# Every second weight piece in two transfers of half the partitions each

## The chip, the cores and the metric

The kernel runs on all 8 cores of one Trainium2 chip. Each core runs the same program on its own share of the tokens and reads its own copy of the weights; the cores exchange nothing. The time of a run is the device time of its slowest core, in microseconds (us), and the time of a kernel is the median of its runs.

## The reference, cut to what matters

One decoder layer of width 2048 works on 512 prompt tokens and 8 sample requests of 8 tokens, all in 32-bit floats:

```
xn = rmsnorm(x) * g1
z  = xn @ w_in                      # conv group, q, k, v, output gate, input and forget gates
y_conv = rmsnorm(b * conv3(c * xt)) # short gated convolution
h      = mlstm(q, k, v, gates)      # matrix memory, 4 heads, exact per-token recurrence
x = x + concat(y_conv, sigmoid(o) * rmsnorm(h)) @ w_out
hn = rmsnorm(x) * g2
x = x + (silu(hn @ w_gate) * (hn @ w_up)) @ w_down      # 2048 -> 5632 -> 2048
y = rmsnorm(x) * gf
```

A core computes 64 prompt rows and one sample request, 72 rows in all, and for the recurrence also the keys of all 512 prompt tokens. Nearly all bytes that it moves are weights.

## The kernel before

**Pieces.** The weights lie in memory as pieces of 128 partitions by 1024 floats (two blocks of 128 rows by 512 columns side by side). A piece is 4 KB on each partition, 512 KB in all. `STREAM` lists all 392 of them in the order in which they are used: 48 pieces of the `w_mix` array and 48 of `w_conv` (the input projection), 32 of `w_out`, 176 of `w_ffn` (gate and up) and 88 of `w_down`.

**The way of a piece.** SyncE (SP) issues one transfer for each piece, in the order of `STREAM`, from memory into a buffer `raw` (`load_weights`, L402). ScalarE (ACT) copies it, rounded to the matmul's format, into `whi` (L875). VectorE (DVE) writes the difference `raw - whi` over the same buffer as `wlo` (L1171). TensorE (PE) multiplies each half of the piece with the two parts of the activations in three matmuls (L482, L483, L484; L540 to L542 for the keys): six matmuls of 512 columns for a piece.

**What holds a transfer back.** Before SP issues piece `n` it waits until the matmuls that read the last content of its buffer are done (`before[n]`, L398), and until ACT has rounded piece `n - 36` (`FLIGHT`, L400). SP has no other work until the output is stored, but it takes everything in order: a wait of one piece holds back all later ones. Each piece in flight counts up a semaphore of its own, one of 36 in turn (`w_in`), by 16 when its transfer has landed, and ACT waits on that count before it rounds the piece (L874). So a piece can be used only when all of its transfer is there.

**Other transfers.** The tokens (`xr`, `vraw`, `xo`) go over SP's queue at the start, and the final norm's gain `gf` in the middle (L416). `gf` and `xo` have 72 partitions, with 8 KB on each; the index rows (`index_s`) are one row of memory read for 128 partitions over ACT's queue, and `gf` is one row of memory read for 72.

Of the kernel before, what the change touches and what calls it, by code (L numbers as in the profile page):

```python
# [26 lines left out]
P = 128  # L27
# [72 lines left out]
LOOK = 4  # L100
AHEAD = 6
FLIGHT = 36


FIRST_USES = [("xo0", 1), ("xo1", 2), ("xo2", 3), ("tr0", 0), ("tr1", 0)]
# [26 lines left out]
WIDE += [("num8", h) for h in HEADS8] + [("memory8", h) for h in HEADS8]  # L132
WIDE += [("th", 0), ("th", 1)] + [("tx", n) for n in range(CH)]
WIDE_AT = {x: n for n, x in enumerate(WIDE)}


def released(n):
# [7 lines left out]
def trunk(nc):  # L145
# [15 lines left out]
    with ExitStack() as ctx:  # L161
# [4 lines left out]
        def place(name, shape, where=None, dt=F32):  # L166
            where = top if where is None else where
            off = where[0]
            where[0] += 4 * int(np.prod(shape[1:])) + 31 & ~31
            assert base + where[0] <= nc.sbuf_usable_end, (name, where[0])  # L170
            return nc.alloc_sbuf_tensor_at(name, shape, dt, offset=base + off)
# [65 lines left out]
        rows, tail, m8 = place("rows_s", [5, 2 * TL + 3 * TS]), place("tail", [P, NG, 2 * HALO]), place("m8", [H, 1])  # L237
# [45 lines left out]
        first_ring, raws, los = [], [], []  # L283
# [12 lines left out]
        places = [(n - R1, j, [], always) for j, n in enumerate(range(R1))]  # L296
        mixed_by = lambda q: [("wide", WIDE_AT["mixx", 2 * q + 1] + 1)]
        at_mix = lambda q: SLOT_OF["v0", 2 * q] - 1
# [5 lines left out]
        for start, end, highs, key, told, until in (  # L304
# [5 lines left out]
                (D2, D3, 0, SLOT_OF["v0", 4], [("conv_lo", 1)], always),  # L310
                (A0, W0, 2, LAST["x1"], [("wide", WIDE_AT["score", ST // 2 - 1] + 1)], SLOT_OF["v0", 3] - 1),
                (W0, W0 + 2 * PIECE, 0, LAST["b1"], [("sm", ST)], LAST["g0"]),
# [5 lines left out]
                (Y0, I1, 2, LAST["v1"], [("use", USE["v23"] + 1)], always),  # L318
                (I0, Y0, 0, LAST["out0"] - 3, [("wide", WIDE_AT["th", 1] + 1)], always),
                (D3, M1, 0, LAST["out0"] - 3, [("wide", WIDE_AT["th", 1] + 1)], always),  # L320
                (D0, D2, 0, LAST["out3"], [("use", USE["out3"] + 1)], always)):
# [10 lines left out]
        def deal(pieces, places):  # L332

            place_of, told_of = {}, {}
            for n in pieces:
                places = sorted((x for x in places if n <= x[3]), key=lambda x: x[0])
                _, place_of[n], told_of[n], until = places.pop(0)
                places.append((n, place_of[n], [released(n)], until))
            return place_of, told_of

        at_of, before = deal(range(len(STREAM)), places)
# [9 lines left out]
        bank = lambda use: ps[:, USE_BANK[use], :]  # L351
        wide = lambda *key: ps[:, 4 + WIDE_AT[key] % 4, :]
        S8 = slice(TL, T)
# [4 lines left out]
            "const_in", "ident_in", "vec_in", "index_in", "xo_in", "halo_in", "gf_in", "state_in"))  # L358
        w_in = [sem(f"w_in{j}") for j in range(FLIGHT)]

# [29 lines left out]
        @block.sync  # L390
        def _(sp):
            arrays = {f"out{n}": w_out[n] for n in range(CH)} | {f"down{n}": w_down[n] for n in range(CH)}
            arrays |= {f"g{f}": w_ffn[2 * f] for f in range(FCH)} | {f"u{f}": w_ffn[2 * f + 1] for f in range(FCH)}
            arrays |= {c: w_mix[i] for i, c in enumerate(MIX_CHUNKS)} | {c: w_conv[i] for i, c in enumerate(CONV_CHUNKS)}

            def load_weights(n):
                for what, count in before[n]:
                    sp.wait_ge(counter[what], count)  # L398
                if n >= FLIGHT:
                    sp.wait_ge(hi_ok, n - FLIGHT + 1)  # L400
                chunk, j = STREAM[n]
                sp.dma_start(raws[at_of[n]][:].rearrange("p k c -> p (k c)"), arrays[chunk][j]).then_inc(w_in[n % FLIGHT], 16)  # L402

            sp.dma_start(xo[0:T, :], x_own).then_inc(xo_in, 16)
            sp.dma_start(xo[T:TH, :], x_slots[OWN0 - HALO:OWN0, :]).then_inc(halo_in, 16)

            def load_tokens(q):
                sp.dma_start(xr[:, q], x_slots.rearrange("(t p) d -> p t d", p=P)[:, :, q * XQ:(q + 1) * XQ]).then_inc(x_in[q], 16)
                sp.dma_start(vraw[:, q * 4:(q + 1) * 4, :], kvg_d[:, q * 4:(q + 1) * 4, DK:KVG]).then_inc(vg_in[q], 16)

            for n in range(len(STREAM)):
                if STREAM[n][0] == "k" and STREAM[n][1] % 2 == 0:
                    load_tokens(STREAM[n][1] // 2)
                if n == SLOT_OF["g3", 0]:
                    sp.wait_ge(use_ready, USE["g0"] + 1)
                    sp.dma_start(gf[:], gf_d.to_broadcast([T, D])).then_inc(gf_in, 16)  # L416
                load_weights(n)
            for n, done, count in ((0, y_act, 1), (CH - 1, y_ok, 1), (1, y_ok, 2), (2, y_act, 2)):
                sp.wait_ge(done, count)
                c = slice(n * N, (n + 1) * N)  # L420
                sp.dma_start(y_d[:, c], yg[:, c]).then_inc(y_stored, 16)
            sp.wait_ge(y_stored, 16 * CH)

        @block.gpsimd
        def _(pool):
# [18 lines left out]
            for j in range(KT // 2):  # L444
                pool.wait_ge(wide_ready, WIDE_AT["mixx", j] + 1)
                if j >= YK // 2:
# [418 lines left out]
        def _(act):  # L865
            split = [0]

            def ahead(n):

                while split[0] < len(STREAM) and split[0] <= n:  # L870
                    piece = split[0]
                    for what, count in hi_before[piece]:
                        act.wait_ge(counter[what], count)
                    act.wait_ge(w_in[piece % FLIGHT], 16 * (piece // FLIGHT + 1))  # L874
                    act.activation(hi_of[piece][:], raws[at_of[piece]][:], ACT.Copy).then_inc(hi_ok, 1)  # L875
                    split[0] += 1

# [13 lines left out]
            for b in range(3):  # L891
                act.wait_ge(xof_ok, b + 1)
                k = slice(b * XB, min((b + 1) * XB, KT))
# [27 lines left out]

            turned_high(0)
            ahead(0)
            values_high(0)
            turned_high(1)
# [28 lines left out]
            for j in range(PIECES):  # L954
                first = SLOT_OF["k", j]
                ahead(first + 4)
                if j and j % 2 == 0:
                    key_chunk_end(WITH_KEYS[j * GROUP - 1][0])
                if j == PIECES - 1:
                    break  # L960
                if j % 2:
                    values_high(2 * j + 2)
                ahead(first + (6 if j else 4))
                turned_high(2 * j + 2)
                ahead(first + (7 if j else 5))
                turned_high(2 * j + 3)
                ahead(first + 7)
                if j == 0:
                    square_own(0)
                    square_own(1)  # L970
                if j == 1:
                    act.wait_ge(mso_ok, 1)
                    act.activation(ro[:], mso[:], ACT.Sqrt).then_inc(ro_ok, 1)
                    act.dma_start(consts[:, P:], consts_d[:, P:]).then_inc(const_in, 16)
                    act.dma_start(index[:].rearrange("p a s -> p (a s)"), index_d.to_broadcast([P, 2 * SEQ])).then_inc(index_in, 16)
                if j in (2, 3):
                    square(2 * j - 4, 2 * j - 4, 0)
                    square(2 * j - 3, 2 * j - 3, 0)
                if j == PIECES - 2:
                    for t in range(ST):  # L980
                        square(ST + t, t, 1)
# [128 lines left out]
            for n in range(CH):  # L1110
# [5 lines left out]
                c = slice(n * N, (n + 1) * N)  # L1116
# [28 lines left out]
            for n in range(CH):  # L1145
                ahead(LAST[f"down{n}"] + AHEAD)
                act.wait_ge(x2_ok, n + 1)
                c = slice(n * N, (n + 1) * N)
# [6 lines left out]
            for n in (0, 2):  # L1155
                c = slice(n * N, (n + 1) * N)
# [601 lines left out]
```

## Time and profile before

| | |
|---|---|
| median of 3 runs | 761.68 us (759.97 to 821.64) |
| the profiled execution, its time | 765.69 us |
| its span, first to last instruction, slowest core (1) | 764.1 us |
| spans of the 8 cores | 758.5 to 764.1 us |
| busy on core 1: PE, DVE, ACT, POOL | 695.7, 564.9, 476.8, 37.8 us |
| moved by DMA on core 1 | 215.59 MB, mean 282 GB/s |

All rows are of core 1. A busy PE isn't a PE at its peak, since matmuls overlap in the profile. "DMA share" is the mean busy share of the core's 16 DMA engines; it can pass 1.00 by a little, because a packet counts in the stretch in which it starts. A wait's row has the total, the number of times and the longest. SPq stands for the time that SP spends on issuing transfers, which isn't counted as busy.

### The profile page before, as it was taken

How to read it: one execution, taken by the hardware profiler on the slowest of the kernel's cores; microseconds unless marked ns; L12 is line 12 of the kernel's file. 1: busy time of each engine (PE TensorE's matmuls, PEld its weight loads, DVE VectorE, ACT ScalarE, POOL GpSimd, SP SyncE). 2: the span in 40 equal slices, each digit the busy share in tenths (PEclk: the TensorE clock that was granted, in tenths of full speed). 3: DMA queues.
4: the chain of work that ended last, by engine and by line, in shares of the span. 5: the costliest groups of instructions: out<-in, count | busy, mean ns of one | idle time of the engine just before them, and what ended most of it. 6: DMA issues, size and time to landing. Idle time of an engine off the chain costs nothing.

```text
span 764.1 us, 11807 instructions; the slowest of 8 cores (758.5 to 764.1 us)
## 1 busy us (share of the span) xinstructions
PE 695.7 (91%) x3198; PEld 446.2 (58%) x3198; DVE 564.9 (74%) x671; ACT 476.8 (62%) x557; POOL 37.8 (5%) x81
## 2 busy tenths in 40 slices
PE   2999999899889997998999998899989969998985
PEld 2776677556578874555666655455545536664543
DVE  2774546588587676897999788778778859878775
ACT  3655645655354758576877666667676758666674
POOL 0009000000022300000000000000000000000000
PEclk9999999999999999999999999999999989999998
DMA  8987854676978899899999999999999999999991
GB/s 240 322 271 234 250 152 121 200 229 174 286 228 231 264 317 334 246 312 332 330 286 339 334 314 337 325 325 336 315 335 319 338 329 324 327 320 335 324 304 46
DMA packets 62405, 215.59 MB, mean 282 GB/s; under 512 B 6868, under 2 KB 9172, under 8 KB 62196
## 3 DMA queue, kind: packets, MB, share of 16 engines
q1 hardware_dynamic: 61180, 212.64, 87.3%
q10 hardware_dynamic: 1162, 2.19, 1.0%
q8 instruction: 29, 0.48, 0.2%
q14 instruction: 34, 0.28, 0.2%
HBM read 213.61 MB, written 1.20 MB: 281 GB/s over the span
## 4 chain that ended last, share of the span: by engine, by line
PE 52%; DMA 20%; SPq 13%; DVE 6%; issue 5%; ACT 3%; ACTq 0%; DVEq 0%
DMA raw<-w_ffn 13%; SPq L402 12%; PE ps L482 11%; PE ps L483 11%; PE ps L484 11%; DMA raw<-w_down 5%; PE ps L457 4%; DVE wlo L1171 3%; PE ps L540 3%; PE ps L541 2%; PE ps L542 2%; DMA raw<-w_mix 2%; ACT whi L875 2%; PE ps L746 1%; PE ps L748 1%
## 5 line engine op out<-in xcount | busy, mean ns | idle before, releaser
L1171 DVE TENSOR_TENSOR wlo<-raw,whi 128x1024 fp32r<-128x1024 f32 x392 | 464.7, 1223 | 104.9 <-ACT whi L875 94.8
L875 ACT ACTIVATE whi<-raw 128x1024 fp32r<-128x1024 f32 x392 | 401.6, 1055 | 138.5 <-DMA raw<-w_ffn 59.9
L482 PE MATMUL ps<-whi,xn2hi 128*72 128x512 f32 x352 | 140.0, 398 | 17.3 <-DVE wlo L1171 16.5
L484 PE MATMUL ps<-wlo,xn2hi 128*72 128x512 f32 x352 | 138.5, 394 | 0.0
L483 PE MATMUL ps<-whi,xn2lo 128*72 128x512 f32 x352 | 138.4, 393 | 0.0
L482 PEld LDWEIGHTS ps<-whi,xn2hi 128*72 128x72 f32 x352 | 49.7, 141 | 63.1 <-issue 36.7
L482 PE MATMUL ps<-whi,hhi 128*72 128x512 f32 x176 | 71.6, 407 | 12.7 <-DVE wlo L1171 9.0
L483 PE MATMUL ps<-whi,hlo 128*72 128x512 f32 x176 | 71.2, 404 | 0.0
L484 PE MATMUL ps<-wlo,hhi 128*72 128x512 f32 x176 | 70.8, 402 | 0.0
L482 PE MATMUL ps<-whi,xohi 128*72 128x512 f32 (+1 forms) x144 | 59.4, 413 | 10.9 <-DVE wlo L1171 10.9
L484 PEld LDWEIGHTS ps<-wlo,xn2hi 128*72 128x72 f32 x352 | 49.7, 141 | 31.6
L483 PEld LDWEIGHTS ps<-whi,xn2lo 128*72 128x72 f32 x352 | 49.8, 142 | 26.0
L483 PE MATMUL ps<-whi,xolo 128*72 128x512 f32 (+1 forms) x144 | 57.6, 400 | 0.0
L484 PE MATMUL ps<-wlo,xohi 128*72 128x512 f32 (+1 forms) x144 | 57.5, 399 | 0.0
L482 PEld LDWEIGHTS ps<-whi,hhi 128*72 128x72 f32 x176 | 25.6, 145 | 33.3 <-issue 19.3
L484 PEld LDWEIGHTS ps<-wlo,hhi 128*72 128x72 f32 x176 | 25.7, 146 | 16.7 <-issue 1.7
L482 PEld LDWEIGHTS ps<-whi,xohi 128*72 128x72 f32 (+1 forms) x144 | 20.9, 145 | 23.6 <-issue 14.0
L483 PEld LDWEIGHTS ps<-whi,hlo 128*72 128x72 f32 x176 | 25.6, 146 | 15.2 <-issue 1.1
L482 PE MATMUL ps<-whi,mixhi 128*72 128x512 f32 x64 | 26.4, 412 | 4.8 <-DVE wlo L1171 4.8
L457 PE MATMUL ps<-sm,xr 128*128 128x256 f32 x128 | 28.8, 379 | 0.0
L540 PE MATMUL ps<-xThi,whi 128*128 128x512 f32 x64 | 26.6, 416 | 2.3 <-DVE wlo L1171 2.3
L484 PEld LDWEIGHTS ps<-wlo,xohi 128*72 128x72 f32 (+1 forms) x144 | 20.9, 145 | 13.3 <-issue 0.9
(320 smaller groups left out, 693.3 us busy)
## 6 DMA issues: line engine op xcount, KB each, us to landing
raw<-w_ffn SPq DMA_DIRECT2D x176, 512.0 KB, 19.2
raw<-w_down SPq DMA_DIRECT2D x88, 512.0 KB, 19.4
raw<-w_mix SPq DMA_DIRECT2D x48, 512.0 KB, 8.3
raw<-w_conv SPq DMA_DIRECT2D x48, 512.0 KB, 6.2
raw<-w_out SPq DMA_DIRECT2D x32, 512.0 KB, 11.9
xr<-x_slots SPq DMA_DIRECT2D x4, 1024.0 KB, 11.4
vraw<-w_kvg SPq DMA_DIRECT2D x4, 272.0 KB, 12.6
xo<-x_own SPq DMA_DIRECT2D x1, 576.0 KB
```

Of the source, the lines that this page charges most:

```text
L402: sp.dma_start(raws[at_of[n]][:].rearrange("p k c -> p (k c)"), arrays[chunk][j]).then_inc(w_in[n % FLIGHT], 16)
L457: mm = lambda out, w, x, k, n: pe.matmul(out, w, x, start=k == 0, stop=k == n - 1)
L482: pe.matmul(out, hi(k), whi[:, kk, c], start=k == 0, stop=False)
L483: pe.matmul(out, lo(k), whi[:, kk, c], start=False, stop=False)
L484: ins = pe.matmul(out, hi(k), wlo[:, kk, c], start=False, stop=k == last)
L540: pe.matmul(out, hi, xhi, start=k == 0, stop=False)
L541: pe.matmul(out, hi, xlo, start=False, stop=False)
L542: return pe.matmul(out, lo, xhi, start=False, stop=last)
L746: pe.matmul(out, hi, whi[:, kk, c], start=False, stop=False)
L748: ins = pe.matmul(out, hi, wlo[:, kk, c], start=False, stop=False)
L875: act.activation(hi_of[piece][:], raws[at_of[piece]][:], ACT.Copy).then_inc(hi_ok, 1)
L1171: tt(los[j][:], raws[j][:], hi_of[piece][:].bitcast(F32), ALU.subtract).then_inc(lo_ok, 1)
```

## The change

Pieces with an even number go as before. A piece with an odd number goes in two transfers of 64 partitions by 4 KB, 256 KB each, one issued right behind the other: first partitions 64 to 127, then 0 to 63. Both count up the piece's semaphore, so ACT waits for 32 where it waited for 16. As 36 is even, each of the 36 semaphores serves either whole pieces or split ones. The bytes, the buffers, the order of the pieces and all instructions of ACT, DVE, PE and GpSimd stay as they are.

```diff
+assert FLIGHT % 2 == 0
...
+def piece_rows(n):
+    return [slice(P // 2, P), slice(0, P // 2)] if n % 2 else [slice(0, P)]
...
                 chunk, j = STREAM[n]
-                sp.dma_start(raws[at_of[n]][:].rearrange("p k c -> p (k c)"), arrays[chunk][j]).then_inc(w_in[n % FLIGHT], 16)
+                raw = raws[at_of[n]][:].rearrange("p k c -> p (k c)")
+                for rows in piece_rows(n):
+                    sp.dma_start(raw[rows], arrays[chunk][j][rows]).then_inc(w_in[n % FLIGHT], 16)
...
-                    act.wait_ge(w_in[piece % FLIGHT], 16 * (piece // FLIGHT + 1))
+                    act.wait_ge(w_in[piece % FLIGHT], 16 * len(piece_rows(piece)) * (piece // FLIGHT + 1))
```

SP's list grows from 408 rows to 598 in the same order; the lists of the other engines are the same. In the gate and up projections SP's list before has one row for each piece, with its waits:

```order
L402 DMA raw_225<-w_ffn 128x1024 [waits piece_used,hi_ok]
L402 DMA raw_227<-w_ffn 128x1024 [waits piece_used,hi_ok]
L402 DMA raw_182<-w_ffn 128x1024 [waits piece_used,hi_ok]
L402 DMA raw_209<-w_ffn 128x1024 [waits piece_used,hi_ok]
```

and now, on SP from the third of these pieces on:

```order
L410 DMA raw_182<-w_ffn 128x1024 [waits piece_used,hi_ok]
L410 DMA raw_209<-w_ffn 64x1024 [waits piece_used,hi_ok]
L410 DMA raw_209<-w_ffn 64x1024
L410 DMA raw_211<-w_ffn 128x1024 [waits piece_used,hi_ok]
L410 DMA raw_213<-w_ffn 64x1024 [waits piece_used,hi_ok]
L410 DMA raw_213<-w_ffn 64x1024
L410 DMA raw_184<-w_ffn 128x1024 [waits use_ready,hi_ok]
```

The piece in `raw_209` has become two transfers, and only the first carries the waits.

## Rows read from the trace of the kernel before

**Rows 1.** Busy time by stage: us, busy us and instructions of each engine, PE's clock, DMA.
```profile
0.00:20.00 20.00, 5.92 (x28) 4.72 (x29) 5.43 (x10) 7.53 (x12) 0.94 (x7) 1.00 0.82 245
20.00:60.00 40.00, 40.00 (x181) 28.39 (x180) 26.54 (x40) 21.27 (x28) 2.79 (x4) 1.00 0.93 298
60.00:150.00 90.00, 90.00 (x442) 62.94 (x440) 49.36 (x76) 50.45 (x67) 16.75 (x7) 1.00 0.61 183
150.00:250.00 100.00, 89.10 (x483) 65.05 (x483) 72.42 (x141) 46.70 (x62) 10.09 (x40) 0.97 0.78 233
250.00:300.00 50.00, 48.32 (x264) 36.58 (x263) 34.85 (x47) 37.69 (x58) 7.20 (x24) 1.00 0.96 302
300.00:356.00 56.00, 50.99 (x228) 30.65 (x226) 47.11 (x57) 33.50 (x45) 0.00 (x0) 0.97 0.95 297
356.00:420.00 64.00, 63.49 (x281) 39.08 (x282) 60.39 (x58) 51.93 (x54) 0.00 (x0) 1.00 1.01 320
420.00:500.00 80.00, 74.27 (x327) 43.80 (x326) 64.46 (x59) 54.07 (x55) 0.00 (x0) 1.00 1.00 326
500.00:600.00 100.00, 90.55 (x381) 50.42 (x380) 80.60 (x74) 68.48 (x70) 0.00 (x0) 1.00 0.99 328
600.00:700.00 100.00, 90.22 (x374) 53.44 (x373) 78.01 (x71) 67.65 (x72) 0.00 (x0) 0.95 1.00 327
```

**Rows 2.** Waits from 400 to 745 us: engine, line <- releaser: total us, times, longest.
```profile
ACT whi L875 <- DMA raw<-w_ffn: 59.9, 103, 1.9
...
ACT whi L875 <- DMA raw<-w_down: 30.6, 53, 1.3
```

**Rows 3.** SP's longest wait from 250 to 400 us, and ACT's on transfers before 60 us.
```profile
SPq L398 <- PE ps L484: 59.4, 43, 6.6
...
ACT whi L875 <- DMA raw<-w_mix: 3.1, 4, 1.9
```

**Rows 4.** SP's piece issues by array: ns min/median/max, first and last start; last row: landing.
```profile
L402 SPq DMA_DIRECT2D raw<-w_ffn x176: 327/1062/4159, 309.6 to 590.9; - x176
L402 SPq DMA_DIRECT2D raw<-w_down x88: 329/1292/4285, 592.6 to 733.5; - x88
L402 SPq DMA_DIRECT2D raw<-w_out x32: 327/328/926, 253.4 to 307.9; - x32
...
DMA to landing us min/median/max: 4.4/19.1/24.4
```

**Rows 5.** DMA packets from 420 to 500 us: count, MB; SP's queue: share of 16 engines.
```profile
DMA packets 7151, 26.10 MB, mean 326 GB/s; under 512 B 792, under 2 KB 792, under 8 KB 7145
q1 hardware_dynamic: 7145, 26.03, 99.5%
```

**Rows 6.** Around the landing of gf: its issue, then 4 us stretches, columns as rows 1.
```profile
gf<-final_g SPq DMA_DIRECT2D x1, 576.0 KB
...
388.00:392.00 4.00, 4.00 (x19) 2.45 (x18) 4.00 (x5) 3.04 (x4) 0.00 (x0) 1.00 0.98 337
392.00:396.00 4.00, 4.00 (x19) 2.47 (x18) 3.53 (x5) 3.02 (x4) 0.00 (x0) 1.00 1.01 279
396.00:400.00 4.00, 4.00 (x19) 2.43 (x18) 4.00 (x4) 3.15 (x3) 0.00 (x0) 1.00 1.01 226
400.00:404.00 4.00, 4.00 (x22) 2.51 (x20) 4.00 (x5) 2.48 (x4) 0.00 (x0) 1.00 1.01 344
404.00:408.00 4.00, 4.00 (x19) 2.47 (x18) 3.73 (x5) 3.40 (x4) 0.00 (x0) 1.00 1.02 351
```

**Rows 7.** Packets of 55 to 57 us, where the index rows land over ACT's queue (q10).
```profile
q10 hardware_dynamic: 60, 0.18, 26.3%
```

## The prediction

> **What bounds the kernel now.** I read the busy time by stage first, because the share of a whole span mixes stages. The reader should look at the last two columns of [rows 1]. From 356 us on the DMA engines are busy all the time (share 0.99 to 1.01) at 320 to 328 GB/s, and from 250 to 356 us nearly so (0.95 and 0.96). Before that they are not: 0.61 from 60 to 150 us, 0.78 from 150 to 250 us.
>
> A busy engine need not be the one that is waited for, so the waits come next. From 400 to 745 us ACT waits 59.9 + 30.6 = 90.5 us for pieces to land, 156 times [rows 2]. The other candidates have room there: from 420 to 500 us DVE is busy 64.46 of 80 us and ACT 54.07 [rows 1]. From 250 to 400 us it is SP that waits, 59.4 us for matmuls to free buffers [rows 3], so there the transfers run ahead of their use, but with only 4 to 5% of idle DMA time. The DMA engines are therefore the bound from about 390 us to the end, and any work added to them after 250 us soon is too.
>
> How fast they go is the number that matters. From 420 to 500 us SP's queue moved 26.03 MB in 99.5% of 16 x 80 us [rows 5]: 1273.6 us of engine time for 6355 packets of 4 KB, **200 ns a packet**. A piece is 128 such packets, 8 for each engine, so 1.60 us. With every engine busy, the kernel gets slower exactly by what lengthens the mean packet.
>
> **The change part by part.** From 250 us on SP issues 32 + 176 + 88 = 296 pieces [rows 4], of which 148 are now split.
>
> *More issues.* SP issues 196 transfers more. An issue takes 327 to 329 ns when the queue takes it at once; the median of 1062 to 1292 ns of the later pieces [rows 4] is SP standing in front of a full queue, as the same form took 328 ns for the pieces of w_out. Three issues for two pieces need about 1.0 us where two pieces take 3.2 us. I cost them at nothing; what hides them is the backlog in the queue, since a piece lands 19.1 us after its issue [rows 4], some 12 pieces behind. Were that cover gone, 0.33 us for each of 148 pieces would show, 49 us.
>
> *More completions.* Each engine reports each transfer once: 792 packets of under 512 B for the roughly 50 pieces of [rows 5], 16 for each. They are inside the 200 ns. A few hundred more tiny packets for each engine I put at 1 us in all; bounds 0 and 3.
>
> *Narrower transfers.* This is the term that decides. No transfer of 64 partitions is in the trace. The nearest is gf: 576 KB on 72 partitions, in the midst of pieces, the only narrow transfer in the busy part. While it lands, the rate falls from 337 to 279 and 226 GB/s with the engines still fully busy (1.01), and then rises to 344 and 351 for as long [rows 6]. So its packets, and those of the pieces beside it, take longer, and no engine is idle. In packets: at 226 GB/s it is 293 ns, at 344 to 351 GB/s 191 ns. It isn't that gf reads one row of memory again and again, as the index rows do the same for 128 partitions, at 26.3% of 32 us for 0.18 MB, some 191 ns for 4 KB [rows 7]. What is left is how few partitions it covers.
>
> My reading of this is a model: a piece on all 128 partitions gives each of the 16 engines a way into SBUF to itself, and in a transfer of half the partitions all engines crowd on half of the ways, two on each. A crowded packet then takes 293 ns, and an uncrowded one between 191 ns (when others hold back, as behind gf) and 200 ns. How many are crowded depends on how the engines stand to each other. If all work at the same transfer at a time, each packet of a split piece is crowded, half of all. If they are spread at random over the 12 pieces in flight, two engines that could meet on a way each spend 3/4 of their packets on their own way and 1/4 on the other's; they meet with a chance of 3/16 + 3/16 = 3/8. With 12 pieces in flight nothing keeps 16 engines in step, so I take 3/8, and 191 ns for the rest: 0.375 x 293 + 0.625 x 191 = 229 ns. Against 200 ns that is 29 ns on each of the 16 packets that an engine moves in two pieces, 0.46 us for each split piece, and **148 x 0.46 = 68 us**.
>
> The bounds: below, nothing, if the crowding is peculiar to gf. Above, two values. In step and with nothing given back: 0.5 x 293 + 0.5 x 200 = 246.5 ns, 0.74 us for a split piece, 110 us. Or the whole net price of gf for each split piece: gf lost (47 + 100 - 18 - 25) x 4 us = 416 KB against 326 GB/s, 1.28 us for 590 KB, so 1.13 us for 524 KB, 168 us.
>
> The Trainium skill speaks against this change in two places. SBUF — State Buffer, section "Door 1: The DMA port swizzle", has transfers on partitions 0 to 63 reach 8 of 16 ports, and gives 196 GB/s for them against 328 on all 128 at 1 MiB; DMA: Bandwidth & Descriptors, section "Rules for kernel authors", says of two transfers to disjoint partition halves "Don't bother — they serialize". By those two figures a split piece would take 1.67 times as long, an estimate of 1.07 us more, 158 us in all. The trace agrees in the sign, with 226 against 337 GB/s around gf, but no run here has yet shown a half.
>
> *Idle time that takes some of it up.* From 250 to 356 us the engines have 4% of 50 and 5% of 56 us idle [rows 1], 5 us that the added work fills first. The lead that transfers have there goes too, and SP's 59.4 us of waiting [rows 3] with it, but neither shortens the end, which follows from the sum of DMA work.
>
> *Before 250 us.* Of the 48 split pieces there, those from 60 us on lie beside PE, with 22 to 39% of DMA time idle: nothing. In the first 45 us the start waits on weights (3.1 us of ACT, [rows 3]), and some 9 split pieces pass at 0.46 us: at most 4, I take 3 us.
>
> **The sum:** 68 + 1 - 5 + 3 = **67 us** on the profiled execution's 765.69 us. That execution lies 4 us above the median of 761.68, so on the median it gives **829 us**, 8.8% slower.
>
> **The rivals.**
>
> *No effect.* Gf is slow for a reason of its own (its 8 KB rows, or 72 rows that don't divide evenly among 16 engines), and halves move at 200 ns a packet. Then the idle time covers the rest: 763 us. For it: each engine moves the same bytes in the same number of 4 KB packets as before, and the order in the queue is kept. Against it: the packets of the pieces beside gf got slow too, at full share. Within 2%.
>
> *Full price.* Halves move at the price of gf throughout: 168 + 1 - 5 + 3 = 167 us, 929 us. For it: the drop to 226 GB/s came while gf made up only part of the traffic. Against it: 72 partitions from 0 up crowd one side alone, while here both halves are always in flight; and behind gf part was given back at once.
>
> *Faster.* The 200 ns are not the best these engines do: behind gf, 4 KB took 191 ns. If the even march of equal pieces is what holds them at 200, and a different order of partitions in every second piece breaks it up, all DMA work from 250 to 745 us, 0.96 x 50 + 0.95 x 56 + 389 = 490 us, goes at 191 ns: 490 x 9/200 = 22 us less, 740 us, 2.9% faster. It decides if fewer than 9 packets in 100 are crowded, where 293 and 191 ns average to 200. Against it: the first thing a narrow transfer did was to slow its neighbours.
>
> *The issue is the bound.* If the median issue of 1.25 us were SP's own cost, three with their waits of about 0.15 us would take 4.2 us for two pieces against 3.2: 148 x 1.0, 909 us. The 328 ns for w_out speak against it. A change that does nothing isn't likely otherwise, as SP's list shows each split.
>
> **How the numbers follow.** Forecast 0.60, no effect 0.14, faster 0.08, full price 0.12, issue 0.06. A measurement of this kernel tells about 2% (15 us) from no change. Slower by more than that: 0.60 + 0.12 + 0.06, less 0.02 for a forecast that shrinks below it, 0.76; within, 0.16; faster, 0.08. The range runs from the no-effect case, with the spread of the runs below it, 758, up past the in-step bound (761.7 + 109 = 871), 890; it leaves out the full price, the issue bound and most of the faster case.
>
> **What would show it.** Right: DMA share still 1.0 from 356 us on, with 280 to 290 GB/s in place of 326; about 229 ns for 4 KB; ACT's waits on w_ffn and w_down up by some 60 us; DMA bound from about 300 us; the first 250 us nearly the same; SP's wait on buffers between 250 and 400 us mostly gone. The model is wrong if the rate holds at 326 GB/s, or if it falls while the DMA share falls too: then issue, not the ways, would be short. Wrong in size if the mean packet is 250 ns or more (in step), or if engines spread so that they rarely meet.

## The result and the profile after

The changed kernel takes 936.09 us (median of 4 runs, 927.86 to 961.86); the kernel before, on the same chip, 761.29. The ratio is **1.2195, interval 1.216 to 1.2231**: 927.9 us against 761, 167 us or 22% slower. It is taken from the two shortest executions, though the granted clock is 0.97 to 0.98 on every core of all four, so the clock doesn't explain their spread of 34 us. In the profiled execution (961.86 us) three cores of die 0 (cores 0 to 3) took 936.0 to 960.2 us, the other five 910.5 to 917.8; all rows of it are of core 4, one of the five, span 917.8 us. Core 4 took 761.2 us before; it lost 157 us. The loss differs by core, from 147 us (core 7) to 199 us (core 2).

The stages first, as in [rows 1] (us, busy us and instructions of PE, PEld, DVE, ACT and POOL, PE's clock, DMA share, GB/s; PEld is the loading of TensorE's weights):

```profile
0.00:20.00 20.00, 6.15 (x28) 4.94 (x29) 5.66 (x11) 7.10 (x11) 0.94 (x7) 1.00 0.87 206
20.00:60.00 40.00, 35.94 (x147) 24.69 (x146) 23.68 (x36) 20.57 (x27) 0.53 (x2) 0.91 1.04 240
60.00:150.00 90.00, 90.00 (x440) 63.80 (x440) 49.37 (x68) 46.88 (x65) 17.95 (x8) 1.00 0.79 196
150.00:250.00 100.00, 89.10 (x475) 63.34 (x474) 70.87 (x147) 50.94 (x64) 8.61 (x32) 0.97 0.98 229
250.00:300.00 50.00, 50.00 (x286) 39.69 (x285) 34.11 (x42) 32.48 (x53) 8.70 (x32) 1.00 1.04 233
...
420.00:500.00 80.00, 57.84 (x224) 29.07 (x221) 47.19 (x42) 38.88 (x40) 0.00 (x0) 0.98 1.04 245
500.00:600.00 100.00, 75.92 (x301) 38.56 (x302) 64.44 (x59) 53.79 (x55) 0.00 (x0) 1.00 1.03 255
600.00:700.00 100.00, 74.73 (x296) 37.77 (x295) 62.26 (x57) 53.04 (x54) 0.00 (x0) 1.00 1.04 248
```

Read the last two columns. From 420 us on the DMA engines are as busy as before (1.03 to 1.04) and move 245 to 255 GB/s where they moved 326 to 328. PE's count says what that does: 224 matmuls from 420 to 500 us instead of 327. In the start, to 60 us, PE loses 34 matmuls; from 60 to 250 us, where DMA time was to spare, it does nearly what it did (440 and 475, against 442 and 483), though the DMA share went up from 0.61 to 0.79 and from 0.78 to 0.98.

The packets of core 4 from 420 to 500 us, as in [rows 5]:

```profile
DMA packets 5590, 19.63 MB, mean 245 GB/s; under 512 B 879, under 2 KB 879, under 8 KB 5513
...
q1 hardware_dynamic: 5585, 19.57, 103.2%
```

1.032 x 16 x 80 us for 19.57 MB, or 4778 times 4 KB, is **277 ns a packet** instead of 200. (The share stays over 1 for hundreds of us, so the times of some packets must overlap; by the rate alone, 245 GB/s is 4 KB for each of 16 engines every 268 ns, and 326 GB/s every 201. Below I use these net figures. The stretch holds gf; from 250 to 900 us as a whole core 4 has 247 GB/s, 265 ns.)

The waits of core 4 from 400 us to 880, as in [rows 2] (engine, line, releaser: total us, times, longest):

```profile
DVE wlo L1179 <- ACT whi L883: 171.9, 197, 4.3
ACT whi L883 <- DMA raw<-w_ffn: 128.9, 125, 4.5
...
ACT whi L883 <- DMA raw<-w_down: 51.0, 47, 1.6
```

ACT waits 179.9 us for pieces, 90.5 before, and DVE, which needs ACT's result, waits 171.9 us for ACT. SP's waits from 250 to 400 us, as in [rows 3], are all short now:

```profile
SPq L404 <- PE ps L465: 4.8, 2, 2.9
SPq L404 <- PE ps L756: 4.4, 1, 4.4
SPq L404 <- DVE mixlo L1467: 4.2, 1, 4.2
SPq L404 <- PE ps L492: 0.8, 2, 0.6
```

The 59.4 us that SP waited for matmuls to free buffers (L484, now L492) are 0.8 us: transfers no longer run ahead of their use. Last SP's issues, as in [rows 4] (ns min/median/max, first and last start):

```profile
L410 SPq DMA_DIRECT2D raw<-w_ffn x264: 466/1400/4364, 320.3 to 697.2; - x132
L410 SPq DMA_DIRECT2D raw<-w_down x127: 450/1469/2683, 699.1 to 879.1; - x127
L410 SPq DMA_DIRECT2D raw<-w_out x48: 334/598/2607, 260.6 to 318.1; - x48
...
DMA to landing us min/median/max: 8.4/22.7/27.6
```

An issue stands longer than before (1400 ns against 1062) though two of three carry half as much, and a transfer lands 22.7 us after it: the queue is full, and the engines behind it are slow. In all the trace has 588 transfers of pieces where it had 392: 196 more, as the prediction counts, not the 190 of the two lists.

### The profile page after: what moved, and what is told of

Its sections match the earlier page's. It is cut to its first block, busy times and chain, and to the rows that moved or that the text cites. A ratio compares the mean times of both kernels' runs of the same rounds, so it can differ in the third digit from the quotient of the medians.

```text
span 960.2 us, 12003 instructions; the slowest of 8 cores (910.5 to 960.2 us)
## 1 busy us (share of the span) xinstructions
PE 741.1 (77%) x3198; PEld 438.7 (46%) x3198; DVE 574.1 (60%) x671; ACT 483.5 (50%) x557; POOL 35.8 (4%) x81
## 4 chain that ended last, share of the span: by engine, by line
SPq 36%; DMA 27%; PE 25%; issue 5%; DVE 4%; ACT 3%; ACTq 0%; DVEq 0%
SPq L410 34%; DMA raw<-w_ffn 15%; DMA raw<-w_down 11%; PE ps L490 4%; PE ps L492 4%; PE ps L491 4%; PE ps L465 3%; DVE wlo L1179 2%; ACT whi L883 2%; DMA raw<-w_conv 2%; PE ps L549 1%; PE ps L548 1%; PE ps L550 1%; SPq L417 1%; PE ps L754 1%
## 5 line engine op out<-in xcount | busy, mean ns | idle before, releaser
L1179 DVE TENSOR_TENSOR wlo<-raw,whi 128x1024 fp32r<-128x1024 f32 x392 | 473.9, 1226 | 292.1 <-ACT whi L883 283.5
L883 ACT ACTIVATE whi<-raw 128x1024 fp32r<-128x1024 f32 x392 | 407.1, 1056 | 339.2 <-DMA raw<-w_ffn 193.8
L490 PE MATMUL ps<-whi,xn2hi 128*72 128x512 f32 x352 | 143.9, 409 | 118.5 <-DVE wlo L1179 117.7
L492 PE MATMUL ps<-wlo,xn2hi 128*72 128x512 f32 x352 | 139.0, 395 | 0.0
L490 PE MATMUL ps<-whi,hhi 128*72 128x512 f32 x176 | 74.8, 425 | 59.6 <-DVE wlo L1179 55.9
L492 PE MATMUL ps<-wlo,hhi 128*72 128x512 f32 x176 | 71.9, 408 | 0.0
L492 PEld LDWEIGHTS ps<-wlo,xn2hi 128*72 128x72 f32 x352 | 50.0, 142 | 31.9 <-issue 0.4
L492 PE MATMUL ps<-wlo,xohi 128*72 128x512 f32 (+1 forms) x144 | 59.2, 411 | 0.0
L492 PEld LDWEIGHTS ps<-wlo,hhi 128*72 128x72 f32 x176 | 26.3, 149 | 17.4 <-issue 2.7
L492 PEld LDWEIGHTS ps<-wlo,xohi 128*72 128x72 f32 (+1 forms) x144 | 21.6, 150 | 14.1 <-issue 2.2
```

The source lines that it names most:

```text
L490: pe.matmul(out, hi(k), whi[:, kk, c], start=k == 0, stop=False)
L492: ins = pe.matmul(out, hi(k), wlo[:, kk, c], start=False, stop=k == last)
L1179: tt(los[j][:], raws[j][:], hi_of[piece][:].bitcast(F32), ALU.subtract).then_inc(lo_ok, 1)
```

## The experiments

In each diff, "-" is a line of the changed kernel. Times are medians; kernels told together with one time of before shared a chip with it. Rows are of core 4 where no other is named, in the columns of [rows 1]. Each kernel ran twice (e6 four times), those without computation once.

### What in the split costs time

Four kernels keep the odd pieces split and change one property of the split. Before took 769.22 us on the chip of e3, e2 and e7, and 761.61 on that of e1.

**e3_every_other**: as many transfers, of as many partitions and bytes each, but each spans the whole range.

```diff
-    return [slice(P // 2, P), slice(0, P // 2)] if n % 2 else [slice(0, P)]
+    return [slice(1, P, 2), slice(0, P, 2)] if n % 2 else [slice(0, P)]
```

> The odd pieces go in two transfers of 64 partitions by 4 KB, first the odd-numbered partitions, then the even-numbered ones, so each transfer has half of the partitions but spans all of them. Theory A (ways, tied to which partitions a transfer covers): faster than the change by most of its loss, 762 to 810 us. Theory A' (only the number of partitions matters): about 928 us. Theory B (count of transfers): about 928 us.

Measured: 769.76 us (766.75 to 772.77), no difference.

```profile
420.00:500.00 80.00, 73.59 (x324) 43.20 (x322) 65.12 (x60) 54.74 (x56) 0.00 (x0) 1.00 1.01 329
```

With 329 GB/s the whole loss is gone. So it isn't the number of transfers, their size, SP's issues, the completions or the higher count that ACT waits for: it is **which** 64 partitions a transfer covers. (The edit also moves the rows that a transfer reads in memory; m1 takes the two apart in part.)

**e2_columns**: each odd piece in two transfers of all partitions and 2 KB each.

```diff
-    return [slice(P // 2, P), slice(0, P // 2)] if n % 2 else [slice(0, P)]
+    return [slice(0, N), slice(N, 2 * N)] if n % 2 else [slice(0, 2 * N)]
...
-                    sp.dma_start(raw[rows], arrays[chunk][j][rows]).then_inc(w_in[n % FLIGHT], 16)
+                    sp.dma_start(raw[:, rows], arrays[chunk][j][:, rows]).then_inc(w_in[n % FLIGHT], 16)
```

> The odd pieces go in two transfers of 256 KB as in the change, but cut by columns: each covers all 128 partitions with 2 KB on each. Theory A (ways: what costs is that a transfer covers only half of the partitions): near the kernel before, 762 to 780 us, since no transfer is narrow; a packet of 2 KB may cost a little more than half of one of 4 KB. Theory B (count: each further transfer of a split piece costs a fixed time, some 1.1 us): near the changed kernel, about 928 us.

Measured: 776.19 us (775.26 to 777.12), 0.9% over before, at 323 GB/s:

```profile
420.00:500.00 80.00, 75.31 (x331) 44.56 (x330) 64.30 (x60) 54.27 (x55) 0.00 (x0) 1.00 0.99 323
```

The price of smaller packets is some 7 us, not 167.

**e7_quarters**: four transfers of 32 partitions for an odd piece.

```diff
-    return [slice(P // 2, P), slice(0, P // 2)] if n % 2 else [slice(0, P)]
+    return [slice(i, i + P // 4) for i in (96, 64, 32, 0)] if n % 2 else [slice(0, P)]
```

> The odd pieces go in four transfers of 32 partitions each, 96 to 127 first and 0 to 31 last. Theory A with ways shared by the two quarters of a half: no worse than two halves, about 928 us. Theory B (each further transfer costs 1.1 us): three further transfers for each odd piece, 761 + 3 x 167 = 1262 us. In between: fewer partitions still, fewer ways still.

Measured: 938.64 us (938.26 to 939.02), 1.220 times before, as much as the change.

```profile
420.00:500.00 80.00, 56.89 (x217) 29.13 (x216) 46.00 (x42) 38.79 (x39) 0.00 (x0) 0.94 1.04 243
```

Two more issues for every second piece, and half the partitions in each transfer, cost nothing further that shows. The issue isn't the bound, and a quarter in a transfer is no narrower, to the engines, than a half. (The two quarters of a half follow each other here; no run parts them.)

**e1_low_first**: partitions 0 to 63 first.

```diff
-    return [slice(P // 2, P), slice(0, P // 2)] if n % 2 else [slice(0, P)]
+    return [slice(0, P // 2), slice(P // 2, P)] if n % 2 else [slice(0, P)]
```

> The change with the order of the two halves turned round: partitions 0 to 63 first, then 64 to 127. Theory A (two engines share a way in a half): the two sides are alike, so about 928 us. Rival (the reversed order itself costs, because the later half lies ahead of the earlier one in memory): well under 928 us, towards 761.

Measured: 939.43 us, ratio 1.2336 (1.2248 to 1.2424), and 242 GB/s from 420 to 500 us. The order of the halves gives nothing back.

### The price of a half by itself

**m1_stream** leaves out all computation: SP streams pieces of `w_ffn` into a ring of 40 buffers, in eight stages of 64 pieces, each waiting for the one before.

```diff
+STAGES = [
+    lambda n: [WHOLE],
+    lambda n: [LOW, LOW],
+    lambda n: [UP, UP],
+    lambda n: [UP, LOW],
+    lambda n: [UP, LOW] if n % 2 else [WHOLE],
+    lambda n: [LOW, UP] if n % 2 else [WHOLE],
+    lambda n: [slice(1, P, 2), slice(0, P, 2)] if n % 2 else [WHOLE],
+    lambda n: [UP, LOW] if n % 4 == 3 else [WHOLE],
+]
...
+                        sp.dma_start(raws[j][half, :], src[LOW]).then_inc(w_in[j], 16)
...
+                        sp.dma_start(raws[j][half, :], src[UP]).then_inc(w_in[j], 16)
```

> No computation: SP alone streams pieces of w_ffn into 40 buffers, 64 pieces a stage, and waits for all to land between the stages. The outputs are zeros. Stages: whole pieces; lower halves only; upper halves only; every piece as upper then lower half; every second piece upper then lower; every second piece lower then upper; every second piece in odd and even partitions; every fourth piece split. Theory A: whole 320 to 330 GB/s; one half alone 205 to 220 (each packet 300 to 320 ns, half the ways); upper then lower alone 205 to 330, rising in a stage if the engines fall out of step, as in the run with all pieces split; every second split 245; odd and even partitions 320 to 330; every fourth split 280 if in proportion. If one half alone goes as fast as whole pieces, the ways are not what is short.

The middle of each stage on core 7, in the order of the list (us, DVE, POOL, PE's clock, DMA share, GB/s):

```profile
10.00:105.00 95.00, 0.00 (x0) 0.00 (x0) 1.00 1.00 332
115.00:270.00 155.00, 0.00 (x0) 0.00 (x0) 1.00 1.04 205
285.00:435.00 150.00, 0.00 (x0) 0.00 (x0) 1.00 1.04 205
450.00:575.00 125.00, 0.00 (x0) 0.00 (x0) 1.00 1.04 236
600.00:710.00 110.00, 0.00 (x0) 0.00 (x0) 1.00 1.04 244
745.00:840.00 95.00, 0.00 (x0) 0.00 (x0) 1.00 1.04 255
875.00:945.00 70.00, 0.00 (x0) 0.00 (x0) 1.00 1.00 330
980.00:1055.00 75.00, 0.00 (x0) 0.00 (x0) 1.00 1.03 298
```

Whole pieces go at 332 GB/s, one half alone at 205, the lower and the upper alike. That is 197 ns for a 4 KB packet against 320. Every second piece split gives 233 to 270 GB/s on the eight cores, mean 252, with the upper half first, and 251 to 279, mean 263, with the lower half first. The plain sum of the two prices lies between: 0.5 x 320 + 0.5 x 197 = 259 ns, 254 GB/s. These stages have no matmul and no ACT: the loss is in the transfers alone.

The two stages of one half alone read both halves of each piece from memory, as the fourth stage does, but put them into the same 64 partitions (the last two lines of the diff, where `half` is LOW or UP): 203 to 210 GB/s on the eight cores against 232 to 254 with the halves in their own places. So the partitions written matter by themselves. For the rest of the way, from 236 to 332 GB/s, no run moves the partitions without the memory rows.

### Half and twice as many splits

**e5_every_fourth** (same chip, before 761.61) splits 74 pieces after 250 us instead of 148.

```diff
-    return [slice(P // 2, P), slice(0, P // 2)] if n % 2 else [slice(0, P)]
+    return [slice(P // 2, P), slice(0, P // 2)] if n % 4 == 3 else [slice(0, P)]
```

> Only every fourth piece is split (74 of the 296 pieces from w_out on, in place of 148). Theory A with a price for each crowded packet: half of the loss, 761 + 84 = 845 us. Theory C (a narrow transfer anywhere in the queue holds up the engines that stand at other pieces too, so the loss grows less than in proportion): well above 845 us, up to 928. Theory A with engines that find a free order: below 845 us.

Measured: 894.35 us, ratio 1.1744 (1.1632 to 1.1856). Half the splits cost 133 of the change's 167 us, where a price for each split would make it half.

```profile
300.00:356.00 56.00, 50.50 (x225) 30.29 (x226) 48.35 (x57) 33.47 (x45) 0.00 (x0) 0.97 1.03 271
...
500.00:600.00 100.00, 75.57 (x301) 38.11 (x300) 63.84 (x58) 53.43 (x54) 0.00 (x0) 1.00 1.04 258
```

The sum of the two prices would be 0.25 x 320 + 0.75 x 197 = 228 ns, 287 GB/s, and the stream's short last stage had 271 to 326, mean 299. In the kernel it is 271 and then 258. So, if a packet of a half takes no more than 320 ns, some packets of whole pieces are slowed as well: the mean of 254 ns leaves 232 for them.

**e4_all_split** (before 769.22) splits all pieces.

```diff
-    return [slice(P // 2, P), slice(0, P // 2)] if n % 2 else [slice(0, P)]
+    return [slice(P // 2, P), slice(0, P // 2)]
```

> Every piece is split as the change splits the odd ones. Theory A with engines in step: twice the loss, 761 + 2 x 167 = 1095 us. Theory A with engines out of step (crowded 1/2 of the time in place of 3/8): the mean packet grows by a third of the change's growth, about 985 us. Theory B (count): 1095 us.

Measured: 900.13 us in the profiled execution and 867.18 in the other. Twice the splits cost less than the change, where the expectation had two to three hundred us more than before. The cores differ: core 0 (span 812.4 us) gets its rate back in the midst of the run,

```profile
420.00:500.00 80.00, 60.77 (x236) 30.76 (x234) 49.90 (x45) 42.23 (x45) 0.00 (x0) 0.98 1.03 261
500.00:600.00 100.00, 89.95 (x382) 50.52 (x382) 80.08 (x74) 67.57 (x70) 0.00 (x0) 1.00 1.03 325
```

and core 6 (898.5 us) doesn't:

```profile
500.00:600.00 100.00, 75.34 (x300) 38.28 (x299) 63.38 (x58) 53.42 (x54) 0.00 (x0) 1.00 1.04 254
```

The same transfers of the same sizes run at 325 GB/s on one core and at 254 on another. So the price of a half isn't fixed; it depends on something that differs by core and time. It isn't a property of the core: in the other execution core 6 took 796.6 us, hardly more than the shortest core there.

**e6_every_twelfth** splits one piece in twelve (`n % 12 == 11`).

> Only every twelfth piece is split (about 25 of the 296 from w_out on). In proportion to the change: 761 + 28 = 789 us. By the course of every fourth (133 of 167 us): about 45 to 90 us, 806 to 850.

Measured: 802.05 us against 803.01 for before. That chip granted a TensorE clock of 0.81 to 0.82 from 420 us on and PE was busy all the time from 420 to 600 us, so PE was the bound, and the time tells nothing of the transfers. Their rate stayed at 322 to 325 GB/s on core 4.

### Do engines that stand apart crowd less?

The prediction took it that they do. Two knobs are meant to move it: a lag put on some engines, and the number of pieces in flight. How far apart the engines then stand, no row shows.

**m2_late** (no computation, as m1) starts each stage with two whole pieces, then one transfer to 8 partitions, which is to give 0, 4, 8 or 12 more packets to some of the engines, and then 56 pieces.

```diff
+STAGES = [(FUL, 0), (FUL, 4), (FUL, 8), (FUL, 12), (FLU, 4), (UL, 0), (UL, 4), (UL, 8)]
...
+                    if n == 0 and late:
+                        long = w_down[0, 0].rearrange("(q r) c -> q (r c)", r=16)
+                        sp.dma_start(spare[0:32:4, 0:late * KP * N], long[:, 0:late * KP * N]).then_inc(w_late, 16)
```

> No computation: SP alone streams pieces into 30 buffers, 58 pieces a stage; outputs are zeros. Each stage begins with 2 whole pieces; then, in some stages, one transfer to 8 partitions only, of 16, 32 or 48 KB each, puts 4, 8 or 12 packets more on 8 of the 16 engines, so that these stand later by 1, 2 or 3 half transfers; then 56 pieces follow. Stages: every second piece upper then lower half, with 0, 4, 8, 12 packets; every second piece lower then upper with 4; every piece upper then lower with 0, 4, 8. Theory P (two engines share a way in a half, and how the two stand to each other decides; the 8 late engines are those that own the lower half's ways): with 4 packets the upper-then-lower stages come near whole pieces, 290 to 325 GB/s; with 0, 8 and 12, and lower-then-upper with 4, they stay at 220 to 260. Theory C (any narrow transfer in the queue holds up all engines alike): all stages at 230 to 260, whatever the packets.

The stages with every second piece split and 0, 4, 8 and 12 packets of lag, on core 1:

```profile
10.00:110.00 100.00, 0.00 (x0) 0.00 (x0) 1.00 1.03 245
145.00:250.00 105.00, 0.00 (x0) 0.00 (x0) 1.00 1.04 240
270.00:380.00 110.00, 0.00 (x0) 0.00 (x0) 1.00 1.04 218
420.00:520.00 100.00, 0.00 (x0) 0.00 (x0) 1.00 1.04 185
```

The means of the eight cores are 246, 243, 222 and 207 GB/s. A lag of 4 packets, half of an engine's share of a piece, brought nothing of what the theory of phases wanted, and a longer one goes with lower rates. (The stage with the lower half first and 4 packets ran from 191 GB/s on core 3 to 269 on core 0, in stretches of 20 us between 600 and 640.) With all pieces split the lag does nothing: the means are 237, 237 and 238.

**m3_depth** (no computation) compares a full queue with 4 and 2 pieces in flight.

```diff
+STAGES = [(ALL, 64, RING), (ALL, 64, 4), (HALVES, 64, RING), (HALVES, 64, 4), (HALVES, 64, 2), (FOURTH, 192, RING), (FOURTH, 64, 4), (FOURTH, 64, 2)]
...
+                    if n >= depth and depth < RING:
+                        sp.wait_ge(w_in[(at - depth) % RING], done[(at - depth) % RING])
```

> No computation; SP alone streams pieces into 40 buffers; outputs are zeros. Stages: whole pieces, queue full; whole, 4 pieces in flight; every second piece split, queue full; the same with 4 and with 2 pieces in flight; every fourth split, queue full, 192 pieces; the same with 4 and 2 in flight, 64 pieces each. If one half alone goes at 204 GB/s and whole pieces at 323, and nothing else happens, every second split goes at 250 and every fourth at 282. Theory D (engines apart are worse): few in flight bring 250 and 282 or as near as the control with 4 whole pieces in flight allows, and the full queue lies below, falling in the long stage. Theory S (the prediction's: engines apart are better): few in flight are slower than the full queue, by more than the control. Theory C (it doesn't matter): equal but for the control's loss.

Core 7: whole pieces with a full queue and with 4 in flight; every second split, likewise; every fourth split with a full queue in three stretches of one long stage, and with 4 in flight.

```profile
10.00:100.00 90.00, 0.00 (x0) 0.00 (x0) 1.00 0.99 335
115.00:210.00 95.00, 0.00 (x0) 0.00 (x0) 1.00 1.00 327
220.00:340.00 120.00, 0.00 (x0) 0.00 (x0) 1.00 1.04 228
371.00:470.00 99.00, 0.00 (x0) 0.00 (x0) 1.00 1.03 264
700.00:800.00 100.00, 0.00 (x0) 0.00 (x0) 1.00 1.04 285
800.00:900.00 100.00, 0.00 (x0) 0.00 (x0) 1.00 1.04 277
900.00:1000.00 100.00, 0.00 (x0) 0.00 (x0) 1.00 1.04 261
1080.00:1145.00 65.00, 0.00 (x0) 0.00 (x0) 1.00 1.01 291
```

With every fourth piece split, the full queue starts near the sum (287) and gets slower as it runs: the means of the eight cores are 279, 263 and 255. With 4 in flight seven cores hold 280 to 298 (on the eighth the stage lay partly outside the stretch). With every second split there is no such gain: mean 256 with a full queue, 247 with 4, and single cores go either way. The stages with 2 in flight leave the engines idle between pieces and tell nothing more.

Then the kernel itself with 4 in flight (before 761.17), by one wait more in front of each issue:

```diff
+                if n >= 4:
+                    m = n - 4
+                    sp.wait_ge(w_in[m % FLIGHT], 16 * len(piece_rows(m)) * (m // FLIGHT + 1))
```

**e9_whole_depth4**, the control: no piece split, 4 in flight.

> Control: whole pieces, but SP issues a piece only when the one 4 before it has landed. If 4 in flight keep the engines busy, 761 us; if gaps come in, up to 800.

Measured: 765.18 us in the profiled execution, 327 GB/s from 420 to 500 us; 804.28 us in the other, in which one die was granted a clock of 0.84 to 0.87. The wait by itself costs some 4 us.

**e10_fourth_depth4**: every fourth piece split, as in e5, 4 in flight.

> Every fourth piece split, with 4 pieces in flight. Theory D: 282 GB/s, about 845 us, well below the 894 us of the full queue. Theory S: above 894 us. Theory C: 894 us and the control's loss.

Measured: **826.65 us**, ratio 1.0876 (1.0741 to 1.1011), where the full queue took 894.35.

```profile
420.00:500.00 80.00, 66.45 (x277) 36.45 (x278) 58.56 (x55) 49.35 (x52) 0.00 (x0) 1.00 0.99 292
...
600.00:700.00 100.00, 85.08 (x342) 49.19 (x343) 70.35 (x66) 60.82 (x66) 0.00 (x0) 0.93 0.98 290
```

Now the sum holds: 8 packets x (320 - 197) ns is 0.98 us for a split piece, 74 of them 73 us; 65 us were measured, and 290 to 292 GB/s where the sum has 287. So in e5 the deeper queue cost the other 68 us, with no split added.

**e8_change_depth4**: the change, 4 in flight.

> The change with 4 pieces in flight. Theory D: 250 GB/s in place of 245, so 900 to 925 us, less the control's loss. Theory S: slower than the change, above 940 us. Theory C: 928 us and the control's loss.

Measured: 960.34 us, ratio 1.2635 (1.2556 to 1.2715), slower than the change by 3%.

```profile
420.00:500.00 80.00, 56.56 (x218) 28.65 (x215) 45.69 (x41) 37.95 (x39) 0.00 (x0) 0.96 1.02 234
```

What helps every fourth doesn't help every second. Here the result is the one expected by the prediction's own theory, under the name S (engines apart are better); for every fourth it is that of theory D (engines apart are worse).

## Why the prediction was wrong, step by step

**Right: the bound and the kind of loss.** The DMA engines were the bound, and every bit of time added to them shows: the DMA share stayed at 1.03 to 1.04 while the rate fell, ACT's waits on pieces rose, and PE's count fell. "What is left is how few partitions it covers" was nearly right: not how few, but that they lie in one half (e3 against the change, 769.76 against 928 us). The issues and the completions were free (e3 has as many, and loses nothing).

**Right: SP's wait. Too small: the start.** By the sum of its stages PE has done 1090 matmuls at 250 us, 1134 before: 44 fewer at 0.2 us each, some 9 us late, most of it in the first 60 us, where at most 4 us were predicted. At 300 us it is 22 fewer, some 4 us. SP's 59.4 us went, and its end didn't matter. The DMA bound came earlier than said, at 250 us, and almost at 150 (0.98), as the loss was larger.

**Wrong: the size of "Narrower transfers".** The step that failed is "With 12 pieces in flight nothing keeps 16 engines in step, so I take 3/8, and 191 ns for the rest: 0.375 x 293 + 0.625 x 191 = 229 ns". Measured by the same rows it is 277 ns; net of the overlap 268, and 265 over the whole stretch from 250 us on. In numbers, 64 to 67 ns more on 16 packets is 1.02 to 1.07 us for a split piece, not 0.46, and 152 to 159 us for 148 of them, not 68. With the small terms, + 1 - 5 + 3, it makes 151 to 158 us, and core 4 lost 157, so nearly the whole miss is in this term. The prediction's own sign for a wrong size, a mean packet of 250 ns or more, came up. (Other cores lost up to 199 us. Cores lie further apart than before: 911.5 to 926.3 us in the execution of 927.92 us, against 758.5 to 764.1.) Three things were in the failed step:

- *The price, 293 ns.* It came from 4 us in which gf was only part of the traffic. A half by itself takes 320 ns (m1). This price read off a mixed stretch was too low.
- *The rest, 191 ns.* "Uncrowded" packets were to go faster than in a stream of whole pieces. Whole pieces take 197 ns by themselves (m1), and the stages with every second split are near the plain sum of both prices, 259 ns. The 344 and 351 GB/s behind gf [rows 6] need not be a rebound at all: in the kernel before, 4 us stretches away from gf reach as much (351 from 372 to 376 us, 345 in the line below the list). In the changed kernel the rate dips to 164 to 201 GB/s some 18 us after gf's issue, and the 10 us behind it have 234 to 252, no more than the rest of the stretch.
- *The share, 3/8.* Engines apart were to meet less often, and so only 3/8 of all packets were to be crowded. This is the largest part: with the measured 320 and 197 ns, 3/8 would make 243 ns, and the measured 265 to 268 ns are a share of 0.55 to 0.58. They lie a little above the 259 of full crowding, not below. Whether the sign of the argument was wrong too isn't settled. A lag of 8 and 12 packets takes the stream from 246 to 222 and 207 GB/s (m2), and fewer pieces in flight give every fourth split 827 us for 894 (e10 against e5). But for every second split, the prediction's own case, fewer in flight are slower, 960 us for 928 (e8), and the stream gains nothing (m3).

```profile
412.00:416.00 4.00, 4.00 (x19) 2.42 (x18) 3.69 (x4) 2.20 (x3) 0.00 (x0) 1.00 1.00 345
```

With 259 ns alone the term would have been 58 ns x 16 x 148 = 137 us, and the time 898 us. What the remaining 6 to 9 ns a packet are, some 14 to 21 us, isn't shown; whole pieces slowed by split ones, as in e5, would fit.

**The rivals.** "Full price", 929 us, has the time of the change (927.9), and its price of 1.13 us for a split piece is near the measured 1.02 to 1.07. But a fixed price isn't the mechanism, so the hit is in part luck: e5 makes it 1.8 us (133 / 74), e10 0.88 (65 / 74) and e4 0.33 (98 / 296). That it agrees here may be because gf, too, is a narrow transfer amid whole pieces; no run tried it. "No effect" and "faster" are refuted by the rate, "The issue is the bound" by e3 and e7.

The Trainium skill's two places were right in size where I gave them no weight in the sum. For SBUF — State Buffer, "Door 1: The DMA port swizzle", with 196 GB/s against 328, this case has 205 against 332 (m1). For DMA: Bandwidth & Descriptors, "Rules for kernel authors", that halves serialize, m1's stream of upper and lower halves in turn has 236 GB/s: 15% over one half alone, far from 332. The estimate from these pages was 158 us; core 4 lost 157, the slowest core of the two shortest executions 167. As a price for each split piece it isn't borne out any more than "Full price": e5, e10 and e4 speak against it in the same way.

**What stays open.** How the loss divides between the packets of the halves and those of the whole pieces beside them: halves in turn by themselves have 236 GB/s, 278 ns, not 320, so the plain sum may agree by luck. Why every second piece doesn't gain from 4 in flight while every fourth does (e8, e10); why some cores get 325 GB/s with all pieces split (e4); and how the rows of a half are dealt to the 16 engines, since no row of the trace names the engine of a packet. That engines drifting apart is what slows the full queue would fit m2 and the every-fourth cases of m3 and e10, but not e8; the drift itself wasn't measured.

## What to carry to other kernels

Let each transfer span all 128 partitions: whoever must cut a piece cuts it by columns (0.9% here) or takes every other partition (nothing), never a contiguous half, when the DMA engines are the bound. Price a shared resource by a stream that holds only the disputed transfer, at full share, not from a few us of a mixed stretch, and compare a rebound with the ordinary scatter of stretches as short. And an argument that disorder will spread a conflict thin has a sign that must be measured; where it enters a sum, keep the undiluted price as the likeliest value.

## What the runs showed that was not expected

- The loss isn't in proportion to the splits: 74 split pieces after 250 us cost 133 us, 148 cost 167, 296 cost 98 in the better of two runs.
- With every fourth piece split and a full queue the rate falls as the stream runs, 279 to 255 GB/s within 300 us, while 4 pieces in flight hold 280 to 298.
- Four pieces of 512 KB in flight are nearly enough for the full rate of whole pieces: 321 to 327 GB/s against 333 to 335 (m3).
- Lower and upper half alone are equally slow, 205 GB/s, while a stream with every second piece split into odd and even partitions runs at 330 (m1).
